# Which units of work stand beside the attention items, and what the first stage leaves to GpSimd, in a fused streaming-encoder layer

## The edit

It reorders the units: all nine V and all six K units stand beside the five items of branch A, and all sixteen gates beside branch B; the stream of weights follows that order. The buffers of branch A move to where they don't overlap the K of pairs 2 and 3, and some loads wait for other events. In the first stage TensorE does x tile 6 ahead of the sums of squares and tile 7 ahead of the spread of the norm factors; the rests of the branch-A weights go from GpSimd to VectorE. Of the bias mask, one add goes from VectorE to ScalarE and two memsets to GpSimd. Six k_rest and one q_rest of VectorE move into the first three items.

```diff
@@ -49,9 +49,9 @@
 
 
 W_KA, W_VA, W_SPLIT = 2, 3, 4
-T_V, T_V_MORE, T_KEYS = 0, 8, 17
-T_QUERY = [2, 3, 4, 5, 6, 7, 19, 20]
-T_GATE = list(range(10, 17)) + list(range(21, 30))
+T_V, T_V_MORE, T_KEYS = 0, 8, 10
+T_QUERY = [2, 3, 4, 5, 6, 7, 12, 13]
+T_GATE = list(range(14, 30))
 T_BRANCH, T_OUT, T_GU, T_DOWN = 30, 38, 46, 90
 SPLIT_TILES = T_DOWN + FT * KT // 8
 K_PIECES = [(0, 2), (2, 4), (4, 8)]
@@ -69,26 +69,26 @@
 FIRST_B = 5
 BEFORE = [("Q", i) for i in range(6)]
 BESIDE = [
-    ([("V", 0)], [("G", 0)]),
-    ([("V", 1)], [("G", 1)]),
-    ([("V", 2)], [("G", 2)]),
-    ([("V", 3)], [("G", 3)]),
-    ([("V", 4)], [("G", 4)]),
-    ([("V", 5), ("G", 5)], [("V", 6)]),
-    ([("K", 0), ("G", 6)], [("K", 1)]),
-    ([("K", 2), ("Q", 6)], [("K", 3)]),
-    ([("K", 4), ("Q", 7)], [("K", 5)]),
-    ([("V", 7)], [("G", 7)]),
-    ([("V", 8), ("G", 8)], [("G", 9)]),
-    ([("G", 10)], [("G", 11)]),
-    ([("G", 12)], [("G", 13)]),
+    ([("V", 0), ("V", 1)], [("K", 0)]),
+    ([("V", 2), ("V", 3)], [("K", 1)]),
+    ([("V", 4), ("V", 5)], [("K", 2)]),
+    ([("V", 6), ("V", 7)], [("K", 3)]),
+    ([("V", 8), ("K", 4)], [("K", 5)]),
+    ([("Q", 6), ("Q", 7)], [("G", 0)]),
+    ([("G", 1)], [("G", 2)]),
+    ([("G", 3)], [("G", 4)]),
+    ([("G", 5)], [("G", 6)]),
+    ([("G", 7)], [("G", 8)]),
+    ([("G", 9)], [("G", 10)]),
+    ([("G", 11)], [("G", 12)]),
+    ([("G", 13)], []),
     ([("G", 14)], []),
     ([("G", 15)], []),
 ]
 UNITS = BEFORE + [u for parts in BESIDE for part in parts for u in part]
 OWN_UNITS = [u for u in UNITS if u[0] in "QG"]
-SPLITS = [2, 2, 2, 1, 1, 1, 1, 1, 1, 2, 2, 2, 2, 2, 1]
-FIRST_SPLITS = 10
+SPLITS = [1, 1, 1, 1, 2, 2, 2, 2, 2, 2, 2, 2, 2, 2, 2]
+FIRST_SPLITS = 11
 
 
 E_BRANCH, E_OUT, E_GU, E_DOWN = 0, 8, 16, 38
@@ -127,18 +127,16 @@
 
 def w_place(i):
 
-    if i < 10:
-        return i % 8
-    return 2 + (i - 10) % 6 if i < 29 else (0, 1, 3, 4, 5, 6, 7, 2)[(i - 29) % 8]
+    return i % 8 if i < 16 else (2, 0, 1, 3, 4, 5, 6, 7)[i % 8]
 
 
 RAW_PLACES = 17
-RAW_ORDER = [0, 1, 2, 3] * 2 + [4, 0, 1, 2, 3] * 3 + [4, 5, 6, 7, 8, 9, 10, 11, 12, 13, 14, 15, 16]
+RAW_ORDER = [0, 1, 2, 3] * 2 + [4, 0, 1, 2, 3] * 2 + [4, 5, 6, 7, 8, 9, 10, 11, 12, 13, 14, 15, 16, 0, 1, 2, 3]
 
 
 def raw_place(i):
 
-    return RAW_ORDER[i] if i < len(RAW_ORDER) else (i - len(RAW_ORDER)) % RAW_PLACES
+    return RAW_ORDER[i] if i < len(RAW_ORDER) else 4 + (i - len(RAW_ORDER)) % RAW_PLACES - (RAW_PLACES if (i - len(RAW_ORDER)) % RAW_PLACES > 12 else 0)
 
 
 def columns():
...
@@ -244,11 +236,11 @@
         HEADS_AT = V_AT + 35840
         wgt = at("wgt", [P, 2, SEQ], HEADS_AT)
         fail = at("fail", [P, 2, SEQ + 1], HEADS_AT + 8192)
-        h32 = at("h32", [P, KT, OWN], HEADS_AT + 8192)
+        bias = at("bias", [P, H_A, 2 * P], HEADS_AT + 8192)
         wt = at("wt", [P, 2, 8, P], HEADS_AT + 16416)
         w_raw = [at(f"w_raw{n}", [P, 8, P], RAW_AT + 4096 * n) for n in range(4)] + [at("w_raw4", [P, 8, P], HEADS_AT + 24608)]
-        w_raw += [at(f"w_raw{5 + n}", [P, 8, P], KEYS_AT + 4096 * n) for n in range(4)]
-        w_raw += [at(f"w_raw{9 + n}", [P, 8, P], X_AT + 4096 * n) for n in range(8)]
+        w_raw += [at(f"w_raw{5 + n}", [P, 8, P], X_AT + 4096 * n) for n in range(8)]
+        w_raw += [at(f"w_raw{13 + n}", [P, 8, P], KEYS_AT + 4096 * n) for n in range(4)]
         w16 = at("w16", [P, W_PLACES, 2, 8, P], W_AT, F16)
         onehot_sb = at("onehot_sb", [N_BUCKETS, RELW], W_AT + 6 * 4096)
         rel_sb = at("rel_sb", [H_A, RELW], W_AT + 7 * 4096)
@@ -258,8 +250,14 @@
         square_sum = at("square_sum", [P, LIST], SUMS_AT + 2 * piece)
         ktmp = at("ktmp", [P, 2, 2, 384], SUMS_AT)
         sg = at("sg", [P, 2, KT, OWN], SUMS_AT)
+        h32 = at("h32", [P, KT, OWN], SUMS_AT + 2 * piece)
+        qa_hi = at("qa_hi", [P, 4, OWN], SUMS_AT + 2 * piece, F32R)
+        qa_lo = at("qa_lo", [P, 4, OWN], SUMS_AT + 2 * piece + 2112, F32R)
         ckb = at("ckb", [P, PAIRS, PAST], SUMS_AT + 2 * piece)
         rstd_bc = at("rstd_bc", [P, LIST], SUMS_AT + 3 * piece)
+        va = at("va", [P, 4, P], SUMS_AT + 3 * piece)
+        ka_hi = at("ka_hi", [P, 2 * P], SUMS_AT + 3 * piece + 2048, F32R)
+        ka_lo = at("ka_lo", [P, 2 * P], SUMS_AT + 3 * piece + 3072, F32R)
         cvb = at("cvb", [P, PAST // P, H_B * HD], SUMS_AT + 3 * piece)
         k_near = at("k_near", [P, PAIRS, NEAR], SUMS_AT + 4 * piece)
         ka_near = at("ka_near", [P, NEAR], SUMS_AT + 4 * piece + 4608)
@@ -450,9 +448,9 @@
                     sp.wait_ge(kva_lo, i - 1)
                 elif n == 4 and prev is None:
                     sp.wait_ge(kva_done, 2)
-                elif n in (5, 6, 7, 8) and prev is None:
+                elif n >= 13 and prev is None:
                     sp.wait_ge(z_done, through(ITEMS.index(("B", 3))))
-                elif n >= 9 and prev is None:
+                elif n >= 5 and prev is None:
                     sp.wait_ge(v_done, 2 * TILES)
                     sp.wait_ge(more_done, 6)
                 sp.dma_start(w_raw[n][:, :, :], w_stream[W_SPLIT + i]).then_inc(w_loaded[n], 16)
...
@@ -492,30 +488,33 @@
 
             skewed = bass.AP(tensor=row.tensor, offset=row.offset, ap=[[1, P], [RELW, H_A], [1, 2 * P]])
             sp.dma_start(bias[:, :, :], skewed).then_inc(bias_loaded, 16)
-            sp.dma_start(va[:, 3, :], cache_va).then_inc(cache_a_loaded, 16)
-            sp.dma_start(cka[:, :], cache_ka).then_inc(cache_a_loaded, 16)
             by_row = bass.AP(tensor=row.tensor, offset=row.offset + REL, ap=[[RELW, H_A], [SKEYS, DQ], [1, SKEYS]])
             sp.dma_start(s_bias[:, :], by_row).then_inc(s_bias_loaded, 16)
-            for i in range(6, 12):
+            sp.dma_start(cka[:, :], cache_ka).then_inc(cache_a_loaded, 16)
+            for i in range(6, 8):
                 load_w(i)
             sp.wait_ge(kva_scaled, 2)
             sp.dma_start(ka_out, ka_near[:, :]).then_inc(near_stored, 16)
             sp.dma_start(va_out, va_near[:, :]).then_inc(near_stored, 16)
-            sp.wait_ge(tok_summed, 1)
+            for i in range(8, 10):
+                load_w(i)
             sp.wait_ge(x_normed, KT)
             sp.wait_ge(own_reversed, 1)
-            sp.dma_start(ckb[:, :, :], cache_kb).then_inc(cache_b_loaded, 16)
-            sp.dma_start(cvb[:, :, :], cache_vb).then_inc(cache_b_loaded, 16)
-            for i in range(12, 24):
+            sp.dma_start(va[:, 3, :], cache_va).then_inc(cache_a_loaded, 16)
+            for i in range(10, 19):
                 load_w(i)
             sp.wait_ge(more_hi, 4)
             sp.dma_start(kb_out, k_near[:, :, :]).then_inc(near_stored, 16)
-            for i in range(24, 28):
-                load_w(i)
+            sp.wait_ge(z_done, FIRST_B)
+            sp.dma_start(ckb[:, :, :], cache_kb).then_inc(cache_b_loaded, 16)
             sp.wait_ge(v_out, 2 * TILES)
             sp.dma_start(vb_out, v[:, 0, :]).then_inc(v_stored, 16)
             sp.dma_start(vbs_out, v[0:DEC, 2, :]).then_inc(v_stored, 16)
-            for i in range(28, SPLIT_TILES):
+            for i in range(19, 23):
+                load_w(i)
+            sp.wait_ge(pv_done, FIRST_B)
+            sp.dma_start(cvb[:, :, :], cache_vb).then_inc(cache_b_loaded, 16)
+            for i in range(23, SPLIT_TILES):
                 load_w(i)
             for n in range(3):
                 sp.wait_ge(y_ready[n], 1)
@@ -565,11 +564,11 @@
                     if k:
                         square(k - 1)
             square(KT - 1)
+            act.wait_ge(rel_done, 1)
+            act.activation(rel_sb[:, :], bank[3][0:H_A, :, :].rearrange("h b n -> h (b n)"), ACT.Copy).then_inc(rel_copied, 1)
             for n in range(2):
                 act.wait_ge(kva_loaded[n], 16)
                 act.activation(w_hi[:, 2 + n, :, :], w_raw[2 + n][:, :, :], ACT.Copy).then_inc(kva_hi, 1)
-            act.wait_ge(rel_done, 1)
-            act.activation(rel_sb[:, :], bank[3][0:H_A, :, :].rearrange("h b n -> h (b n)"), ACT.Copy).then_inc(rel_copied, 1)
             act.wait_ge(const_loaded, 32)
             act.activation(ident_r[:, :], ident, ACT.Copy)
             act.activation(hide[:, 0:P], hide_raw, ACT.Copy)
@@ -611,6 +610,8 @@
                 k_first(1, k - 6)
             k_first(1, 2)
             act.wait_ge(kva_scaled, 2)
+            act.wait_ge(own_reversed, 1)
+            act.wait_ge(x_normed, KT)
             act.activation(ka_hi[:, :], ka_near[:, 0:2 * P], ACT.Copy).then_inc(ka_hi_done, 1)
             act.wait_ge(own_h, KT)
             act.activation(xn[:, 0, :, :], h32[:, :, :], ACT.Copy, scale=X_LIFT).then_inc(own_16, 1)
@@ -632,6 +633,8 @@
                 v_evict(t)
             split_hi(6)
             split_hi(7)
+            act.wait_ge(bias_loaded, 16)
+            act.activation(bias[:, :, P:], bias[:, :, P:], ACT.Identity, bias=prev_neg).then_inc(bias_ready, 1)
 
             def unit_out(kind, n):
 
@@ -647,8 +650,6 @@
```

(47 more changed lines are left out.)

## What the kernel has to compute

```python
h = rms_norm(x, norm_mix_pre)
qa, ka, va, qb, kb, vb, ga, gb = split(h @ w_in)      # D = 1024; branch A: 8 heads on 2 KV heads, branch B: 8 heads of 64
oa = swa(qa, ka, va, attn_sink, rel_bias)             # window 128, chunks of 64, softmax with sinks and T5 bias
ob = sb(qb, kb, vb)                                   # stick-breaking: z + reverse cumsum of log_sigmoid(-z)
mix = (sigmoid(ga) * (oa @ w_br_a) + sigmoid(gb) * (ob @ w_br_b)) @ w_out
x = x + rms_norm(mix, norm_mix_post)
x = x + rms_norm(swiglu(rms_norm(x, norm_ffn_pre), w_gate_up, w_down), norm_ffn_post)
return x, ka, va, kb, vb                              # prompt of 1024 frames, and 32 new frames over a cache of 256
```

## Baseline

| what | value |
|---|---|
| median of three runs | 395.65 us (395.06 to 396.87) |
| the profiled execution | 393.84 us |
| its slowest core's span (fastest core) | 392.0 us (386.5 us) |
| TensorE busy | 337.1 us (86%) |
| VectorE busy | 268.8 us (69%) |
| ScalarE busy | 237.3 us (61%) |
| GpSimd busy | 46.8 us (12%) |
| mean granted TensorE clock, slowest core | 0.933 |
| chain that ended last, by engine | PE 56%, DVE 21%, ACT 10%, issue 6%, POOL 4%, DMA 2% |

### Its profile

One profiled execution on the slowest core, in us unless ns is written; L12 is line 12 of the kernel. 1 busy time (PEld: TensorE's weight loads), 2 busy tenths in 40 slices (PEclk: granted clock), 3 DMA queues, 4 the chain that ended last, 5 costly groups with the idle time before them and its releaser, 6 DMA issues.

```text
span 392.0 us, 8889 instructions; the slowest of 8 cores (386.5 to 392.0 us)
## 1 busy us (share of the span) xinstructions
PE 337.1 (86%) x3807; PEld 300.0 (77%) x3807; DVE 268.8 (69%) x328; ACT 237.3 (61%) x384; POOL 46.8 (12%) x57
## 2 busy tenths in 40 slices
PE   1995999994977699999999989768089999998992
PEld 1974987793855578687788979668089999998991
DVE  2698399877444255246354686779698999999914
ACT  3795246673466844434265676487068888889820
POOL 0005000010111100000000000659720000000002
PEclk9996899999688969999998999989679999999997
DMA  6993328588333111006108999759728999999201
GB/s 158 312 318 101 123 56 74 109 297 254 104 127 107 55 55 53 3 4 200 74 2 215 315 334 346 226 193 283 273 104 240 302 324 341 338 321 304 102 2 55
DMA packets 21871, 70.60 MB, mean 180 GB/s; under 512 B 2656, under 2 KB 5248, under 8 KB 21832
## 3 DMA queue, kind: packets, MB, share of 16 engines
q1 hardware_dynamic: 21832, 70.03, 58.4%
HBM read 68.24 MB, written 1.79 MB: 179 GB/s over the span
## 4 chain that ended last, share of the span: by engine, by line
PE 56%; DVE 21%; ACT 10%; issue 6%; POOL 4%; DMA 2%; SPq 0%; ACTq 0%; DVEq 0%
DVE w L1174 11%; PE bank L915 11%; PE bank L960 8%; PE bank L894 6%; PE bank L918 6%; PE bank L969 6%; PE bank L1087 4%; PE bank L1028 4%; ACT w L539 3%; DVE square_sum L1200 2%; DMA x_raw<-in_x_list 2%; PE bank L883 2%; PE bank L1050 2%; PE bank L841 1%; ACT L674 1%
## 5 line engine op out<-in xcount | busy, mean ns | idle before, releaser
L1174 DVE SCALAR_TENSOR_TENSOR w<-w_raw,w 128x1024 f16<-128x1024 f32 x112 | 140.6, 1280 | 44.5 <-ACT w L539 44.4
L539 ACT ACTIVATE w<-w_raw 128x1024 f16<-128x1024 f32 x112 | 113.7, 1047 | 1.0 <-PE bank L918 1.0
L915 PE MATMUL bank<-xn,w 128*128 128x132 f16 x1080 | 76.1, 224 | 15.5 <-ACT xn L787 11.4
L915 PEld LDWEIGHTS bank<-xn,w 128*128 128x128 f16 x1080 | 67.2, 99 | 18.6 <-issue 15.2
L918 PE MATMUL bank<-xn,w 128*128 128x132 f16 x544 | 44.2, 224 | 0.0
L918 PEld LDWEIGHTS bank<-xn,w 128*128 128x128 f16 x544 | 35.5, 99 | 0.0
L960 PE MATMUL bank<-w,x 128*128 128x256 f16 (+1 forms) x216 | 30.5, 308 | 2.3 <-DVE w L1174 2.3
L960 PEld LDWEIGHTS bank<-w,x 128*128 128x128 f16 (+1 forms) x216 | 23.1, 110 | 9.7 <-issue 4.4
L1361 DVE TENSOR_TENSOR_SCAN fail<-fail 128x1024 f32<-128x1024 f32 x8 | 18.3, 2292 | 15.6 <-ACT fail L695 15.4
L894 PE MATMUL bank<-w,x 128*128 128x256 f16 (+1 forms) x216 | 25.4, 273 | 0.0
L915 PE MATMUL bank<-act,w 128*128 128x132 f16 x352 | 24.0, 220 | 1.4 <-DVE act L1469 1.4
(11 more groups left out here) (214 smaller groups left out, 556.3 us busy)
## 6 DMA issues: line engine op xcount, KB each, us to landing
w_raw<-in_w_stream SPq DMA_DIRECT2D x114, 512.0 KB, 8.3
x_raw<-in_x_list SPq DMA_DIRECT2D x8, 528.0 KB, 9.8
bias<-rel_scratch SPq DMA_DIRECT2D x1, 1024.0 KB, 18.4
out_kb<-k_near SPq DMA_DIRECT2D x1, 576.0 KB, 2.8
own<-in_x_own SPq DMA_DIRECT2D x1, 528.0 KB, 4.4
w_raw<-in_w_stream SPq DMA_DIRECT2D x4, 128.0 KB, 7.8
w_raw<-in_w_stream SPq DMA_DIRECT2D x2, 256.0 KB, 10.1
ckb<-in_cache_kb SPq DMA_DIRECT2D x1, 512.0 KB, 6.9
```

Source lines behind the costliest of these rows:

```text
L539: act.activation(w16[:, w_place(i), 0, :, :], w_raw[raw_place(i)][:, :, :], ACT.Copy, scale=W_LIFT).then_inc(w_hi_done, 1)
L915: pe.matmul(acc_of(s), w16[:, place, 0, s, :], x[:, m, k_of(s), :], start=first_of(s) and m == 0, stop=False)
L1174: dve.scalar_tensor_tensor(w16[:, w_place(i), 1, :, :], w_raw[raw_place(i)][:, :, :], W_LIFT, w16[:, w_place(i), 0, :, :], ALU.mult, ALU.s ...
```

## A guess before measuring

TensorE was taken as the limit mid-kernel except beside branch A, where items wait for their softmax. From 395.65 us, 20 us in the attention and 7 us in the first stage gave about 369 us, range 361 to 378.

## On the chip

Faster: a run takes 6.1% less time than it did.

The kernel takes 372.12 us (median of four runs, 368.99 to 373.33) against 395.39 us before (395.06 to 396.87): a ratio of 0.9388, 95% interval 0.9334 to 0.9442 (the two medians alone give 0.9411). The forecast was 369 us with 361 to 378. Every ratio is to the kernel before on the same chip; it took 395.4 us on the chip of the first four experiments and 397.0 us on that of the last two.

A forecast was written before the change was run, and what follows sets the result against it.

The forecast's parts named there:

- Branch A was to grow by 7 us over its 49, all its idle time filled: Branch-A items: TensorE work grows from about 31 to 56 us at full clock in a 49 us stage, plus 7.
- A gate beside each softmax makes ScalarE swap its table twice: Branch-A items: each waits for its own softmax, beside a gate forcing two table swaps; no separate size given.
- Eight branch-B steps were to take 7.7 us each, 62 us in all, for about 20 us of net gain in the attention: Branch B: eight items with two gates make 62 us where 91 were spent; net gain about 20 us.
- The idle time and the low clock were taken as given back in full: Attention, 88 to 138 us: 14.8 us idle and some 5 us lost by the clock equal the 20 us gain.
- The first stage was to give 7 us, with TensorE's 4.8 us wait filled by K of tile 6: First stage: K of tile 6 fills the 4.81 us wait, the add shortens, a warmer TensorE helps; 7 us.
- VectorE's normalising chain is the limit there: V stage: beyond 7 us of first-stage gain, this chain, busy 23.66 of 25.5 us, becomes the limit.
- Nothing was counted behind the attention: Behind the attention items: no gain in the sum, which held only 20 us there and 7 in the first stage.

The follow-up runs named there:

- the first four experiments: Kernel before with Exp gates, 386.09 us; kernel after with table swaps put back, 373.04, four splits fewer, 375.26, last queries' rounding behind the transposes' eviction, 364.91.
- the last two: Kernel after with its first stage undone, 379.52 us; kernel after with only two rests of branch-A weights back on GpSimd, 373.61 and 374.97 us.

## Review

### Why the forecast held, and which of its terms did not

The main cause: V and K projections now stand beside the branch-A items, where TensorE had waited for each item's softmax. TensorE was busy 33.45 of 45.95 us there at clock 0.85, with 8.4 us of waits for evicted transposes and 4.1 us for a weight tile rounded behind the first softmax, and is now busy 51.69 of 51.70 us at clock 1.00. Over all fourteen attention items the time fell by 12.0 us, from 148.92 to 136.94: 7.3 us less idle time and 4.7 us less busy time for the same matmuls. With the first stage put back as it was, all the rest of the change still made the kernel 4.4% faster (ratio 0.9556, 0.9507 to 0.9604), of 6.1% in all (ratio 0.9388). The order of the units was not undone by itself, nor was ScalarE's new order beside branch A (an item's softmax ahead of the units' evictions), so their shares in the full stage aren't separated.

- **Branch A was to grow by 7 us over its 49, all its idle time filled: held.** From its first V unit it grew by 5.75 us, from 45.95 to 51.70, with none of its 12.5 us of idle time left, and the wait ahead of that unit fell from 2.3 to 1.0 us.
- **A gate beside each softmax makes ScalarE swap its table twice: true, but the gain doesn't need their removal.** In the kernel before, with the five gates evaluated as Exp so that no swap was needed, 8.8 us went (ratio 0.9777). In the kernel after, with the two swaps per item put back by a one-column Sigmoid, the time was 373.04 us, the branch-A stage 51.66 us in place of 51.70, with 12.5 us more of ScalarE work in it. In these two schedules a swap cost time only where TensorE ran out of work. A swap shows as 1283 ns in the traces; the Trainium skill, page "ScalarE: Activation LUTs", section "What ACT_TABLE_LOAD costs", gives the same 1283 ns and adds about 1380 ns of drain to each switch. The drain isn't seen here: at 95.06 us a load of 1.28 us begins where the V eviction of 94.57 (0.47 us) ends, and the Exp follows at 96.36.
- **Eight branch-B steps were to take 7.7 us each, 62 us in all, for about 20 us of net gain in the attention: this step failed.** (The forecast's own figures, 91 us spent less 62 and 7, give 22.) They took 73.0 us (137.4 to 210.4), and the net gain was 12.0. Of the 11 us over, 7.3 stand in the first two steps (12.9 and 9.8 us) and 3.2 in one of 10.9 us. The 7.7 us were read from one step of the kernel before, and hold for the steps without a disturbance (160.1 to 167.8 in 7.7 us, 167.8 to 175.2 in 7.4). The forecast left out the chain of the first step, in which branch B begins while the new frames' branch-A item (As) is finished. The last two queries stand there now; VectorE evicts them behind the first B item, ScalarE waits for them ahead of evicting the transposes of item As, and TensorE waits 3.5 us for these. The clock was then 0.77 in the next step. With ScalarE's rounding of these queries put behind that eviction, and nothing else changed, the kernel took 364.91 us, some 6 us less than after the change by the ratios (0.9236 against 0.9388), and those two steps took 7.6 and 8.5 us in place of 12.9 and 9.8. Before the change this step held two V units and a gate, and the last two queries stood later, beside K units.
- **The idle time and the low clock were taken as given back in full: half true.** They went from branch A, but 6.5 us of idle time are left in the items, all in branch B, which had 1.4 us before the change (102.97 us with TensorE busy 101.61), and a step of 10.9 us at clock 0.69 follows the weighing of the new frames' B item. The same step had a low clock before (0.82 over 212.1 to 221.4), so the change did not bring it, and filling the stage did not cure it.
- **The first stage was to give 7 us, with TensorE's 4.8 us wait filled by K of tile 6: about right.** That wait is gone and the stretch behind it ran at clock 1.00 in place of 0.80. From ScalarE's rounding of the last x tile to the start of the V stage the profiled core took 23.4 us (26.32 to 49.76) in place of 28.8 (25.96 to 54.77). With the first stage undone and the rest of the change kept, the ratio was 0.9556 against 0.9388, so 6.6 us with some 3 us of doubt; in the traces the way from that rounding to the first V unit was 5.8 us longer (64.4 against 58.6 us, medians of eight cores). With only the two subtractions put back on GpSimd it was 1.2 us longer (59.8), so K of tiles 6 and 7 ahead on TensorE is most of it, and the shorter add the smaller part. Behind it little more came, as forecast: the V stage and the queries took 35.95 us in place of 36.98. That VectorE's normalising chain is the limit there isn't shown: it is busy 23.77 of 25.5 us, but TensorE is busy all 25.5.
- **Nothing was counted behind the attention: 3.8 us were missed.** The forecast did not add up `SPLITS`. Four weight tiles more are split during the items, and VectorE no longer comes late to the first norm. With those four put back behind the items the kernel took 375.26 us (ratio 0.9482), and the stage took 54.66 us in place of 50.21.

So the mechanism of branch A and the size of the first stage held, while 369 us came within some 3 us of 372.12 in part by luck: of the 8 us too much in the attention items, 3.8 us missed in the merge stage and 1.0 us in the V stage and the queries made up for more than half.

### What to carry to other kernels

Put work that waits for nothing beside the stage whose items wait for a chain, and don't take the duration of one step from a full stage for all of its steps: ask for the first and the last of them which waits the work that leaves had hidden. Before moving a unit, read its eviction in program order on every engine: a wait of ScalarE that stands ahead of an eviction TensorE needs can cost more than the unit. And when a schedule table changes, add up what it moves across the stage boundary.

### What the runs showed of the hardware

- The low clock came behind two different things. In the first B step of the kernel after, 3.5 us of idle time were followed by a step at 0.77; with the idle time gone it was 1.00 on all eight cores. But after the 24 small matmuls of 8 columns of the weighing of item Bs, some 3.4 us in which the profile shows TensorE busy without a gap (187.9 to 191.3, clock 1.00 still), the next step ran at 0.69, at 0.70 in the kernel with ScalarE's rounding put behind, and at 0.82 at the same place before the change. These matmuls come out as busy in the profile and yet were followed by a stretch at the lower of the two clocks (1.2 GHz against 2.4), as idle time was. That they are the cause is argued from their place in three traces; it wasn't tried by itself. Traffic alone isn't it: steps with the DMA engines at 0.97 and 0.98 ran at clock 1.00 (the two lines below, before the change and with the rounding put behind).

```profile
221.42:229.12 7.70, 7.70 (x84) 6.79 (x83) 4.98 (x4) 5.78 (x11) 0.00 (x0) 1.00 0.97 320
...
142.90:151.40 8.50, 8.05 (x85) 7.06 (x86) 7.91 (x12) 6.76 (x14) 0.38 (x2) 1.00 0.98 265
```

- One swap of ScalarE's table beside each softmax and one back, some 10.8 us of ScalarE in all, were worth 8.8 us in one schedule and nothing measurable in another.
- VectorE's split of a weight tile took 3.37 us beside a GpSimd subtraction and 1.22 us without it; two adds of 128 x 1056 took 4.62 and 2.61 us.
